# A four-layer transformer kernel: latent attention rearranged, spread rows in two terms, one token-sum product

## The chip, the cores and the metric

One core of a Trainium2 chip. The engines are TensorE (PE, matrix products, with its weight loads PEld), VectorE (DVE), ScalarE (ACT), GpSimd (POOL) and SyncE (SP, which here only issues DMAs); they run side by side and meet at semaphores. The metric is the device time of one execution in microseconds (us), the median over the runs. Views of a profiled execution give times from the start of its span.

## The reference

Two blocks of two layers each on 256 tokens of width 1024, all in float32. First block: RMS norm, a mixer of grouped-query and dilated attention, MLP; then latent attention (MLA), MLP. Second block: a mixer of mLSTM and forgetting attention, convolution FFN; then a state-space mixer (SSM) beside pooling, convolution FFN, with layer norms. What the change touches:

```python
def mla_attention(xn, w_down, q_norm_g, kv_norm_g, w_uq, w_ukv, cos, sin):
    h = xn @ w_down
    c_q, c_kv, k_r = jnp.split(h, [256, 256 + 128], axis=-1)
    q = (rms_norm(c_q, q_norm_g) @ w_uq).reshape(b, s, 16, 64 + 32)
    q_n, q_r = q[..., :64], apply_rope(q[..., 64:], cos[:, None, :], sin[:, None, :])
    k_r = apply_rope(k_r, cos, sin)
    kv = (rms_norm(c_kv, kv_norm_g) @ w_ukv).reshape(b, s, 16, 64 + 64)
    logits = (einsum("bqhd,bkhd->bhqk", q_n, kv[..., :64]) + einsum("bqhr,bkr->bhqk", q_r, k_r)) * scale
    return einsum("bhqk,bkhd->bqhd", softmax(logits), kv[..., 64:])

# forgetting attention: F is one row of 256 tokens per head (8 heads), added along the keys
logits = einsum("bhqd,bhkd->bhqk", q, k) * scale + F[..., :, None] - F[..., None, :]
# mLSTM: a row per head (4 heads) weights the scores; 1 / max(|den|, exp(-m)) and the head norm scale its output
# SSM: a cumulated decay row per head (8 heads), exp(a_cs[l] - a_cs[s]), weights the scores
# every norm: the sum of squares over the 1024 features, for each token
```

## The kernel before

**Weights and products.** The weights stream from memory as 185 chunks of 128 × 2048 numbers: SP starts a DMA into one of three `raw` buffers, ACT rounds the chunk to f32r, a shorter float that PE takes in one pass (`cut`, L1278, into one of four `w_hi` slots, after `chunk_used` says that PE has left it), and POOL subtracts the rounded from the raw chunk (L2741, four instructions of 128 × 512, into `w_lo`). PE forms each product in three f32r terms, high·high, high·low, low·high (`three`, L297 to L299). Products of two plain f32 tiles run as two records on PE. Results stand in eight banks, taken in turn (`claim`); a bank is taken again when an engine has drained it, so a bank's drain can hold PE at its next claim. Each engine runs a program of its own in the order written; nothing is reordered.

**First chunk.** `high_products(..., True)` (L630) multiplies w_hi with xs_hi, then with xs_lo; `low_products` (L636) follows with w_lo and xs_hi. ACT's order there is cut(0), four `high_pair`, then squares for the first norm mixed with cut(1) and cut(2).

**Token sums.** Before each of the five norms of this kind ACT squares eight tiles in pairs, DVE adds the pairs up to one tile of 128 × 512 (two halves of 256 tokens), and `token_sums(i)` (L603) sums over partitions with a product by a table of ones: two f32 products, one for each half, and for i = 0, 2, 4 small ones that give the sums as columns.

**MLA** works in steps of two heads. PE: `c_step(p)` issues the scores of pair p (L767, `pair_scores`), later the turns (transposes, L787) of pair p − 1 and the value products (L798) of pair p − 2, and in between projects what comes next: `uq(n)` queries, `kn(n)` keys, `c_values(n)` values, later the output projection `c_out` (`first_half`). DVE: `queries(n)` (L2386, L2387) and `keys(n)` (L2395, L2396) drain the projections, `pair_maxima` (L2279, L2282) takes row maxima, `pair_probs` (L2293, L2295) divides by the sums, `pair_low` (L1849) takes what rounding left of the output, `add_half` adds halves of the output projection. ACT: `pair_exps` (L1336), `pair_copies` of the turned probabilities (L1355), `pair_high` (L1360), the drain of the values (L1632), and the cuts of chunks ahead. Before the steps PE issues uq(0) to uq(3), kn(0), kn(1), c_values(0).

**Rows spread over partitions.** A row of 256 numbers (one head's) is brought to 128 partitions by a product whose weights are a column of the identity, broadcast: `mH` (L1006, four heads, K = 4 rows of `rowsE`), `mR` (L1040, four, behind the semaphore `m_factors`), the forget gates as an added term in `pair_scores("F", ...)` (L773, sixteen, K = 64) and the decays (L1150, eight, K = 8 rows of `rowsO`). They are plain f32 products.

**mLSTM and forgetting stage.** PE: gates, `ev_mv`, `ev_qk`, mLSTM scores with mH, `ev_mo` with `numerators` (L1014 to L1022), the values `ev_fv`, numerators(2) and (3), two `fox_tile`s, then four steps of two forgetting heads with `factors()` in step 1. DVE drains the values (L2549) and then gates the heads (`gated_head`, L2536); L2451 and L2455 are among the row operations before.

**SSM stage.** PE: `od_pool`, `dt`, four tiles of `od_xbc`; behind the third `o_cols` (turned rows) and decays(0), (1). DVE: four taps of a convolution per tile, and only after the last of them the drain of `o_cols` (L2653); then arguments, ACT's exponentials, DVE's weights (L2673), and PE's `outputs` (L1180).

## Time and profile before

| | |
|---|---|
| median of 3 runs | 1211.06 us (1210.66 to 1213.13) |
| the profiled execution | 1211.06 us; its span 1209.3 us |
| granted TensorE clock, mean | 0.998 |
| PE, PEld busy | 97%, 85% of the span |
| DVE, ACT, POOL busy | 49%, 56%, 78% |
| weight chunks, bytes moved | 185 of 1024 KB, 208.50 MB at a mean of 172 GB/s |

A row of a timeline gives the start, the duration (from the first start to the last end where several instructions are drawn together, with their count), the engine, line and operation, what it writes and reads, and in brackets the idle time before it and who ended it. A matmul record's end is modelled, so records overlap.

### The profile page before, as it was taken

The page shows a single profiled execution, that of the slowest core. Times are in us where ns is not written, and L with a number is a line of the kernel's source. Part 1 is how long each engine was busy: PE and PEld are TensorE (multiplying, and loading weights), DVE is VectorE, ACT ScalarE, POOL GpSimd, SP SyncE. Part 2 cuts the span into 40 slices and gives each one's busy share as a digit, 9 for nine tenths or more (in the row PEclk, how much of TensorE's full clock was granted, in tenths as well). Part 3 has the DMA queues.
Part 4 walks back from the last instruction along what each step waited for, and adds up shares of the span by engine and source line. Part 5 has one row for each costly group of instructions (what it writes and reads, how often), then busy time and mean ns, then how long its engine had stood idle before and what let it go on. Part 6 is the DMA issues. An engine that isn't in the chain of part 4 may idle for free.

```text
span 1209.3 us, 19396 instructions
## 1 busy us (share of the span) xinstructions
PE 1175.0 (97%) x7328; PEld 1029.9 (85%) x7328; DVE 598.1 (49%) x1142; ACT 678.4 (56%) x944; POOL 939.1 (78%) x746
## 2 busy tenths in 40 slices
PE   6999999999989999999999999999999999999997
PEld 6888988888968998888898888888887988888885
DVE  4754354211585244221372746777405575777602
ACT  5664555353665554435446556676536665767631
POOL 6856879889933879988888545999897974999894
PEclk9999999999999999999999999999999999999999
DMA  8743545545531445554655233565564642565551
GB/s 313 225 158 124 172 143 209 193 155 187 196 105 59 152 147 211 199 174 175 217 175 174 105 140 131 200 232 205 174 209 140 220 164 72 208 219 198 203 180 35
DMA packets 33273, 208.50 MB, mean 172 GB/s; under 512 B 3448, under 2 KB 7672, under 8 KB 8744
## 3 DMA queue, kind: packets, MB, share of 16 engines
q1 hardware_dynamic: 29728, 198.17, 46.7%
q10 hardware_dynamic: 3464, 9.19, 2.3%
q8 instruction: 58, 0.95, 0.3%
q14 instruction: 23, 0.19, 0.0%
HBM read 206.29 MB, written 1.59 MB: 172 GB/s over the span
## 4 chain that ended last, share of the span: by engine, by line
POOL 56%; issue 21%; PE 21%; DVE 1%; POOLq 0%; DVEq 0%; ACT 0%
POOL w_lo L2741 56%; PE bank L401 6%; PE bank L297 3%; PE bank L299 3%; PE bank L298 3%; PE bank L403 3%; PE bank L358 0%; PE bank L1150 0%; PE bank L361 0%; DVE arena L2643 0%; PE bank L1180 0%; POOLq L2738 0%; PE bank L1230 0%; PE bank L1250 0%; PE bank L466 0%
## 5 line engine op out<-in xcount | busy, mean ns | idle before, releaser
L2741 POOL TENSOR_TENSOR w_lo<-raw,w_hi 128x512 fp32r<-128x512 f32 x740 | 936.4, 1305 | 252.2 <-ACT w_hi L1278 252.0
L1278 ACT ACTIVATE w_hi<-raw 128x2048 fp32r<-128x2048 f32 x185 | 352.3, 1911 | 159.8 <-DMA raw<-stream 72.0
L401 PE MATMUL bank<-xs,w_hi 128*128 128x512 f32 x960 | 339.4, 399 | 0.0
L403 PE MATMUL bank<-xs,w_lo 128*128 128x256 f32 x960 | 269.6, 281 | 0.0
L401 PEld LDWEIGHTS bank<-xs,w_hi 128*128 128x128 f32 x960 | 180.4, 188 | 44.8
L403 PEld LDWEIGHTS bank<-xs,w_lo 128*128 128x128 f32 x960 | 181.4, 189 | 0.0
L586 PE MATMUL bank<-hT,w_hi 128*128 128x512 f32 x512 | 181.0, 399 | 0.0
L297 PE MATMUL bank<-xs,w_hi 128*128 128x256 f32 x576 | 165.6, 288 | 3.5 <-POOL w_lo L2741 1.2
L298 PE MATMUL bank<-xs,w_hi 128*128 128x256 f32 x576 | 162.9, 283 | 0.0
L299 PE MATMUL bank<-xs,w_lo 128*128 128x256 f32 x576 | 162.9, 283 | 0.0
L588 PE MATMUL bank<-hT,w_lo 128*128 128x256 f32 x512 | 143.8, 281 | 0.0
L297 PEld LDWEIGHTS bank<-xs,w_hi 128*128 128x128 f32 x576 | 110.3, 191 | 8.7 <-issue 6.3
L586 PEld LDWEIGHTS bank<-hT,w_hi 128*128 128x128 f32 x512 | 96.2, 188 | 24.1
L2126 DVE TENSOR_REDUCE tb<-bank 128x256 f32<-128x512 f32 x128 | 82.3, 684 | 62.4 <-PE bank L403 56.3
L298 PEld LDWEIGHTS bank<-xs,w_hi 128*128 128x128 f32 x576 | 110.4, 192 | 0.1
L299 PEld LDWEIGHTS bank<-xs,w_lo 128*128 128x128 f32 x576 | 110.4, 192 | 0.0
L2180 DVE SCALAR_TENSOR_TENSOR bank<-tb,par,bank 128x254 f32<-128x254 f32 (+1 forms) x176 | 85.9, 488 | 40.5 <-ACT bank L1485 35.9
L588 PEld LDWEIGHTS bank<-hT,w_lo 128*128 128x128 f32 x512 | 96.7, 189 | 0.0
L297 PE MATMUL bank<-w_hi,hT 128*128 128x512 f32 x228 | 89.8, 394 | 0.0
L298 PE MATMUL bank<-w_lo,hT 128*128 128x512 f32 x228 | 88.8, 390 | 0.0
L299 PE MATMUL bank<-w_hi,hT 128*128 128x512 f32 x228 | 88.8, 389 | 0.0
L1895 DVE TENSOR_TENSOR tb<-bank,rstd 128x256 f32<-128x256 f32 x16 | 6.7, 421 | 133.6 <-PE bank L588 133.6
(345 smaller groups left out, 1687.4 us busy)
## 6 DMA issues: line engine op xcount, KB each, us to landing
raw<-stream SPq DMA_DIRECT2D x185, 1024.0 KB, 4.9
arena<-ln_rows ACTq DMA_DIRECT2D x5, 1024.0 KB, 5.0
arena<-vec_scratch ACTq DMA_DIRECT2D x8, 256.0 KB, 6.3
con<-consts SPq DMA_DIRECT2D x1, 1288.0 KB
h<-x SPq DMA_DIRECT2D x2, 512.0 KB, 7.7
out<-h SPq DMA_DIRECT2D x4, 256.0 KB, 2.4
con<-pool_mat ACTq DMA_DIRECT2D x1, 768.0 KB, 6.3
vec_scratch<-vec_row ACTq DMA_DIRECT2D x1, 512.0 KB
```

The costliest lines, as they stand in the source:

```text
L297: mm(out, lh, rh, start=start, stop=False, skip_group_check=True)
L298: mm(out, lh, rl, start=False, stop=False, skip_group_check=True)
L299: return mm(out, ll, rh, start=False, stop=stop, skip_group_check=True)
L401: mm(o[j][:, :], hi[:, k, s], xs[:, k, :, :].rearrange("p a t -> p (a t)"), start=(k == tiles_in[0]), stop=False, skip_group_check=True)
L403: last = mm(o[j][:, 0:T], lo[:, k, s], xs_hi[:, k, :], start=False, stop=(k == tiles_in[-1]), skip_group_check=True)
L586: mm(o[j][:, :].rearrange("p (a t) -> p a t", a=2), hi[:, u, s], hT[:, :, k, :], start=(k == 0), stop=False, skip_group_check=True)
L588: last = mm(o[j][:, 0:T], lo[:, u, s], hT_hi[:, k, :], start=False, stop=(k == kt - 1), skip_group_check=True)
L1278: af(w_hi[:, c % CUT].rearrange("p a b -> p (a b)"), raw[:, c % RAW, :], ACT.Copy)\
L1895: v.tensor_tensor(rest_of, part[:, T:2 * T], r_bc, ALU.mult)
L2126: ins = v.tensor_reduce(tb[:, i % 2, j * T:(j + 1) * T], o[:, :].rearrange("p (a t) -> p t a", a=2), AX.X, ALU.add)
L2180: ins = v.scalar_tensor_tensor(t[:, j, tap:T], u[:, j, 0:T - tap], pc("fcw", 132 * layer + 44 * (2 - tap) + ti), t[:, j, tap:T], ALU.mult, ...
L2741: ins = nc.gpsimd.tensor_tensor(w_lo[:, slot_c].rearrange("p a b -> p (a b)")[:, part], raw[:, slot_r, part], w_hi[:, slot_c].rearrange("p ...
```

## The change

Five edits. (1) MLA: on PE uq(0), uq(1), kn(0), kn(1), uq(2), uq(3); c_values(1) ahead of the turns of pair 0; on DVE keys ahead of the later queries, keys(3) after the maxima of step 1, in steps 3 to 5 the low parts after the maxima, `add_half` later; on ACT one cut behind the exponentials of step 0. (2) For i ≥ 1 DVE adds the two halves of the summed squares, and `token_sums` makes one product instead of two. (3) The first chunk is multiplied in the order hi·hi, lo·hi, hi·lo, and cut(1), cut(2) stand earlier in ACT's order. (4) Rows that are spread are kept in two f32r terms on 36 or 40 partitions (`two_terms`: the rounded row from partition 0, what is left of it from partition 32), and the weights are columns of a new table `one_of` (ones where the partition modulo 32 is the column), copied once from new constants and placed last in memory. The buffers for the terms lie in parts of hT. PE waits for `gate_rows_ready` before the first fox tile and for `decay_rows_ready` before the first decays. (5) The drain of `o_cols` comes ahead of the fourth tap.

```diff
-                for j in range(2):
-                    last = mm(o[:, 0:T], ones, squares[:, j * T:(j + 1) * T], start=(j == 0), stop=(j == 1))
+                parts = 2 if i == 0 else 1
+                for j in range(parts):
+                    last = mm(o[:, 0:T], ones, squares[:, j * T:(j + 1) * T], start=(j == 0), stop=(j == parts - 1))
...
-                    for src, ready in ((xs_hi, "xs_hi"), (xs_lo, "xs_ready")):
+                    for src, weights, ready in ((xs_hi, w_hi, "xs_hi"), (xs_hi, w_lo, None), (xs_lo, w_hi, "xs_ready")):
+                        if ready is None:
+                            pe.wait_ge(S("w_lo_ready"), c + 1)
...
+                if p == 1:
+                    c_values(1)
                 if 1 <= p <= 8:
                     pair_turns("C", p - 1, 16)
                 if p == 0:
                     kn(2)
                     kn(3)
-                elif p == 1:
-                    c_values(1)
-                elif p < 6:
+                elif 2 <= p < 6:
                     uq(p + 2)
...
-            for n in range(4):
-                uq(n)
+            uq(0)
+            uq(1)
             kn(0)
             kn(1)
+            uq(2)
+            uq(3)
             c_values(0)
...
-                filled(mm(o[:, 0:T], eye[0:4, i:i + 1].to_broadcast([4, P]), rowsE[0:4, 2, :], start=True, stop=True),
+                filled(mm(o[:, 0:T], one_of[0:36, i:i + 1].to_broadcast([36, P]), head_rows[0:36], start=True, stop=True),
...
+            pe.wait_ge(S("gate_rows_ready"), 1)
...
-                                lambda i: (half(eye, i)[:, 64 * (i % 2) + 4 + i:64 * (i % 2) + 5 + i].to_broadcast([64, P]),
-                                           half(rowsE, i)[:, 1, :]))
+                                lambda i: (half(one_of, i)[:, 4 + i:5 + i].to_broadcast([64, P]), half(gate_rows, i)))
...
-                filled(mm(o[:, 0:T], eye[0:8, i:i + 1].to_broadcast([8, P]), rowsO[0:8, 1, :], start=True, stop=True),
+                if i == 0:
+                    pe.wait_ge(S("decay_rows_ready"), 1)
+                filled(mm(o[:, 0:T], one_of[0:40, i:i + 1].to_broadcast([40, P]), decay_rows[0:40], start=True, stop=True),
...
-            cut(START["c_ukv"] + AHEAD)
             for p in range(11):
...
-                if p == 1:
+                if p == 0:
+                    cut(START["c_ukv"] + AHEAD)
+                elif p == 1:
...
-                    v.tensor_tensor(squares, sums[:, :], squares, ALU.add).then_inc(S("squares_summed"), 1)
+                    link(v.tensor_tensor(squares, sums[:, :], squares, ALU.add))
+                    v.tensor_tensor(squares[:, 0:T], squares[:, 0:T], squares[:, T:2 * T], ALU.add).then_inc(S("squares_summed"), 1)
...
             queries(0)
-            queries(1)
             dve.wait_ge(S("c_factors"), 1)
             keys(0)
-            queries(2)
             keys(1)
-            queries(3)
+            for n in range(1, 4):
+                queries(n)
             for p in range(11):
-                if p >= 3:
+                if p >= 6:
                     pair_low("C", p - 3, (xo_hi, xo_lo), 0)
                 if p < 8:
                     pair_maxima("C", p, 16, lambda i: None, lambda i: q_col)
                 if p == 0:
                     keys(2)
+                elif p == 1:
+                    keys(3)
+                elif 3 <= p < 6:
+                    pair_low("C", p - 3, (xo_hi, xo_lo), 0)
+                if p < 8:
+                    pair_probs("C", p, 16)
+                if 2 <= p < 6:
+                    queries(p + 2)
...
+            def two_terms(dst, src, n):
+
+                link(v.tensor_copy(dst[0:n], src[0:n]))
+                return v.tensor_tensor(dst[32:32 + n], src[0:n], dst[0:n].bitcast(F32), ALU.subtract)
...
+            link(v.tensor_copy(one_of[:, :], cc("pick", 16)))
+            link(v.memset(split_rows.bitcast(F32), 0.0))
...
+            link(two_terms(head_rows, H_, 4))
             v.engine_nop().then_inc(S("rows_ready"), 1)
...
+            link(two_terms(gate_rows, G, 12))
+            v.tensor_copy(gate_rows[64:128], gate_rows[0:64]).then_inc(S("gate_rows_ready"), 1)
             gated_head(2)
             gated_head(3)
...
-                    v.reciprocal(VAR, VAR).then_inc(S("m_factors"), 1)
+                    link(v.reciprocal(VAR, VAR))
+                    two_terms(root_rows, rowsE[:, 5, :], 4).then_inc(S("m_factors"), 1)
...
+                if i == 3:
+                    o = full(dve, "o_cols")
...
+                    evacuated(dve, "o_cols")
                 o = full(dve, ("od_xbc", i))
...
+                if i == 0:
+                    link(v.memset(decay_rows[0:64].bitcast(F32), 0.0))
+                    two_terms(decay_rows, AR, 8).then_inc(S("decay_rows_ready"), 1)
```

## Rows read from the trace of the kernel before

**Rows 1.** The page: busy time, share of the span and instructions of each engine.
```profile
PE 1175.0 (97%) x7328; PEld 1029.9 (85%) x7328; DVE 598.1 (49%) x1142; ACT 678.4 (56%) x944; POOL 939.1 (78%) x746
```

**Rows 2.** PE's waits over the span: us in total, times, longest us.
```profile
PE bank L297 <- POOL w_lo L2741: 1.2, 2, 0.7
```

**Rows 3.** Windows of MLA: us, then busy us per engine, clock, DMA share, GB/s.
```profile
330.40:368.53 38.13, 31.59 (x196) 24.82 (x194) 31.32 (x71) 26.76 (x70) 11.88 (x10) 1.00 0.27 96
346.87:352.10 5.23, 5.23 (x38) 4.32 (x36) 3.45 (x8) 3.23 (x6) 2.20 (x2) 1.00 0.00 0
364.63:368.53 3.90, 2.00 (x11) 1.47 (x9) 3.02 (x8) 2.67 (x9) 0.00 (x0) 1.00 0.00 0
368.53:385.87 17.34, 17.34 (x137) 15.81 (x137) 10.01 (x21) 10.85 (x23) 6.25 (x6) 1.00 0.18 62
```

**Rows 4.** Timeline of DVE in MLA (start us, us, engine, line, operation).
```profile
326.74 0.36 DVE L2386 TENSOR_TENSOR arena<-bank,con 128x256 f32<-128x256 f32 x1
...
333.12 0.69 DVE L2279 TENSOR_REDUCE small<-bank 128x2 f32<-128x512 f32 x1
...
336.39 0.69 DVE L2295 TENSOR_TENSOR arena<-bank,small 128x512 f32<-128x512 f32 x1
...
350.20 0.42 DVE L1849 TENSOR_TENSOR hT<-bank,hT 128x256 fp32r<-128x256 f32 x1 [1.37 <-ACT hT L1360]
```

**Rows 5.** Timeline of ACT in the first step of MLA.
```profile
332.72 1.90 ACT L1278 ACTIVATE w_hi<-raw 128x2048 fp32r<-128x2048 f32 x1
334.52 0.52 ACT L1336 ACTIVATE bank<-bank,small 128x256 f32<-128x256 f32 x1
```

**Rows 6.** Timeline of PE: the token sums of the third norm.
```profile
312.42 1.02 PE L603 MATMUL bank<-tb,con 128*128 128x256 f32 x4
```

**Rows 7.** Timelines of PE and POOL: the first chunk.
```profile
10.07 6.74 PE L630 MATMUL bank<-xs,w_hi 128*128 128x256 f32 x32 [10.07 <-ACT xs L1298]
...
7.69 4.97 POOL L2741 TENSOR_TENSOR w_lo<-raw,w_hi 128x512 fp32r<-128x512 f32 x4 [7.24 <-ACT w_hi L1278]
```

**Rows 8.** Groups of PE by line: busy us, mean ns, idle; one timeline row last.
```profile
L1006 PE MATMUL bank<-arena,con 4*128 4x256 f32 x8 | 2.8, 426 | 0.0
L1040 PE MATMUL bank<-arena,con 4*128 4x256 f32 x8 | 2.0, 387 | 0.0
L773 PE MATMUL bank<-arena,con 64*128 64x256 f32 x32 | 4.2, 376 | 0.0
L1150 PE MATMUL bank<-arena,con 8*128 8x256 f32 x16 | 4.5, 399 | 0.0
...
L299 PE MATMUL bank<-xs,w_lo 128*128 128x256 f32 x576 | 162.9, 283 | 0.0
...
18.56 4.00 PE L636 MATMUL bank<-xs,w_hi 128*128 128x256 f32 x32
```

**Rows 9.** Timelines of DVE, POOL and PE in the mLSTM and forgetting stage.
```profile
605.23 0.41 DVE L2451 TENSOR_TENSOR arena<-arena 12x256 f32<-12x256 f32 x1
...
608.76 1.40 DVE L2455 TENSOR_TENSOR arena<-arena 4x256 f32<-4x256 f32 x1
...
605.66 5.66 POOL L2741 TENSOR_TENSOR w_lo<-raw,w_hi 128x512 fp32r<-128x512 f32 x4 [0.60 <-ACT w_hi L1278]
...
658.47 1.41 DVE L2549 SCALAR_TENSOR_TENSOR arena<-bank,small,arena 128x512 f32<-128x512 f32 x2 [8.12 <-PE bank L299]
...
660.52 5.04 POOL L2741 TENSOR_TENSOR w_lo<-raw,w_hi 128x512 fp32r<-128x512 f32 x4 [0.44 <-ACT w_hi L1278]
...
661.04 0.38 PE L1022 MATMUL bank<-arena,con 128*4 128x128 f32 x2
...
675.08 1.73 DVE L2579 RECIPROCAL arena<-arena 4x256 f32<-4x256 f32 x1
```

**Rows 10.** SSM stage: PE's wait for a bank, and a DVE timeline row.
```profile
PE bank L297 <- DVE small L2653: 1.2, 1, 1.2
...
990.37 1.02 DVE L2673 TENSOR_TENSOR arena<-arena 128x384 f32<-128x384 f32 x2
```

More of the change, by code:

```diff
@@ L148, in build @@
         xm_hi, xm_lo = hT_hi[:, 28:32, :], hT_hi[:, 4:8, :]
+        split_rows, decay_rows = hT_hi[:, 12:15, :], hT_lo[:, 30, :]
+        gate_rows, head_rows, root_rows = (split_rows[:, n, :] for n in range(3))
         xf_hi, xf_lo = hT_lo[:, 0:4, :], hT_hi[:, 24:28, :]
@@ L601, in token_sums @@
                 pe.wait_ge(S("squares_summed"), i + 1)
-                for j in range(2):
-                    last = mm(o[:, 0:T], ones, squares[:, j * T:(j + 1) * T], start=(j == 0), stop=(j == 1))
+                parts = 2 if i == 0 else 1
+                for j in range(parts):
+                    last = mm(o[:, 0:T], ones, squares[:, j * T:(j + 1) * T], start=(j == 0), stop=(j == parts - 1))
                 if i in (0, 2, 4):
                     for t in range(TT):
-                        for j in range(2):
+                        for j in range(parts):
                             last = mm(o[:, T + t:T + t + 1], squares[:, j * T + t * P:j * T + (t + 1) * P], ones[:, 0:1],
-                                      start=(j == 0), stop=(j == 1))
+                                      start=(j == 0), stop=(j == parts - 1))
                 filled(last, ("ssq", i))
@@ L1039, in factors @@
                     for j in range(2):
-                        last = mm(o[:, j * T:(j + 1) * T], eye[0:4, 2 * n + j:2 * n + j + 1].to_broadcast([4, P]),
-                                  rowsE[0:4, 5, :], start=True, stop=True)
+                        last = mm(o[:, j * T:(j + 1) * T], one_of[0:36, 2 * n + j:2 * n + j + 1].to_broadcast([36, P]),
+                                  root_rows[0:36], start=True, stop=True)
                     filled(last, ("mR", n))
@@ L1865, in add_squares @@
                     link(v.tensor_tensor(sums[:, :], sums[:, :], squares, ALU.add))
-                else:
-                    v.tensor_tensor(squares, sums[:, :], squares, ALU.add).then_inc(S("squares_summed"), 1)
+                elif i == 0:
+                    v.tensor_tensor(squares, sums[:, :], squares, ALU.add).then_inc(S("squares_summed"), 1)
+                else:
+                    link(v.tensor_tensor(squares, sums[:, :], squares, ALU.add))
+                    v.tensor_tensor(squares[:, 0:T], squares[:, 0:T], squares[:, T:2 * T], ALU.add).then_inc(S("squares_summed"), 1)
             def residual_rms(keys, i, g, scaled):
@@ L2637, in _ @@
             for i in range(4):
+                if i == 3:
+                    o = full(dve, "o_cols")
+                    oc = o[:, 0:32].rearrange("p (s w e) -> p s w e", s=2, w=2)
+                    link(v.tensor_scalar(small[:, 24:40].rearrange("p (s e) -> p s e", s=2), oc[:, :, 1, :], -1.0, None, ALU.mult))
+                    drained(v.tensor_copy(small[:, 42:58].rearrange("p (s e) -> p s e", s=2), oc[:, :, 0, :]), "o_cols")
+                    evacuated(dve, "o_cols")
                 o = full(dve, ("od_xbc", i))
@@ L2848, in shape_tables @@
     put("sel", sel)
+    put("pick", (p[:, None] % 32 == np.arange(16)[None, :]).astype(f))
     off = np.arange(512) - 255
```

38 lines of the change are left out of this document (14 added, 24 removed).

## The prediction

> **What bounds the kernel now.** The page first. By the busy time of each engine [rows 1], TensorE (PE) works 1175.0 of 1209.3 us; the next, POOL, has 78%, and VectorE (DVE) and ScalarE (ACT) about half. Then PE's waits over the whole span: only 1.2 us stand against w_lo, the low weights that POOL subtracts [rows 2], so the weights stream ahead of PE, and time is gained only by taking products off PE or closing its gaps. The widest stretch with gaps is the latent attention (MLA): in 330.40–368.53 PE is busy 31.59 of 38.13 us, while one of its steps can run without a gap in 5.23, and the stretch behind it, 368.53–385.87, has none [rows 3]. The clock stands at 1.00 in all of them, so a us of PE work is the same everywhere behind the first 16 us.
>
> **1. MLA.** What holds PE is the chain S (scores) → maxima → exponentials → probabilities → T (turns), passing through DVE twice. *The first step.* From 326.74 on DVE does today queries(0), queries(1), keys(0), ...; a queries is two ops of some 0.36 (0.70 to 0.78 in all), a keys two ops over 512 columns, as the 0.69 of the probabilities (1.45 in all) [rows 4]. The new order is queries(0), keys(0), keys(1), queries(1): .70 + 2 × 1.45 + .78 behind 326.74 put the start of S(0), which takes over the bank of uq(1), at 331.15 (today 330.41). But then DVE goes to the maxima at once, where it did queries(2), keys(1), queries(3) before: maxima(0) begin at 332.75 against 333.12. On ACT the weight cut of 1.90 us at 332.72, which now stands ahead of the exponentials of step 0 (334.52) [rows 5], moves behind them. Probabilities(0), today two of 0.69 from 336.39 [rows 4] to 338.0, end at 337.6. PE waits for them today with nothing to do (two waits, 1.6 us); c_values(1), six products of .23 and a fill, 1.47 us, now lies in that hole.
> *Steps 1 to 6.* Keys(3) move behind maxima(1); S(2) takes the bank that kn(3) leaves, which I put free at 340.65: PE stands some 2.6 us there (today S(2) starts at 340.00). The rest of step 2 is some 4.95 us: S(3) at 345.6, today 346.87. From there a step is 5.23 us with no gap if DVE keeps up. Its work per step (maxima, probabilities, low parts, queries) sums to 4.7, and pair_low, which at 350.20 waits 1.37 us for ACT with the maxima queued behind it [rows 4], now comes after them. So S(6) at 345.6 + 3 × 5.23 = 361.3, and the first output product 1.83 later, 363.1, against 368.53: today S(6) starts in the window 364.63–368.53, where PE is busy only 2.00 of 3.90 us [rows 3], waiting for the low part of step 0. Saved: **5.4**. Bounds: −0.7 if only the later start stays, 8.8 if all products of the stretch (29.35 us by their issue) ran without a gap.
>
> **2. Token sums.** For the four later norms DVE adds the halves of the squares and PE makes one 256-column f32 product fewer. Four records take 1.02 us at 312.42 [rows 6], two go: about 0.43 with the fill left. DVE's extra add of 0.42 is covered in three (its sums end 134.4, 308.8 and 413.9; PE comes at 138.7, 312.4 and 418.8). In the fourth (588.96 against 589.67) it is covered too, but one of the two waits for w_lo [rows 2] lies some 30 us behind it, where POOL's subtractions leave no slack, and takes the gain back. Sum **1.3**; bounds 0.4 (the adds become late) and 1.7.
>
> **3. First chunk.** The 32 products at 10.07 end at 16.81, half of them before xs_lo is needed; POOL has w_lo at 7.69 + 4.97 = 12.66 [rows 7], before the middle third starts (about 13.5). The same products in another order, no new wait: **0**, ±0.3. If POOL were later than 13.5, its lateness would be lost whole.
>
> **4. Rows in two terms.** Spreading a row over 128 partitions is today a true f32 product: two records each. PE's busy time [rows 8]: mH 2.8 (4 products), mR 2.0 (4), forget gates 4.2 (16), decays 4.5 (8). Now each is one f32r product, with K up from 4 or 8 to 36 or 40. Such a product takes 0.28 alone (mean 283 ns), and 32 back to back take 4.00, 0.125 each [rows 8]: mH 4 × .28 leaves **1.7** saved; mR .28 + 3 × .12 = .64 leaves 1.4; gates, four pairs of steps at .64, leave 1.6; decays, at .40 a pair instead of 1.12, save .72 a pair. Bounds: nothing, if the wide K were slow; nothing shown speaks for it, since the .28 belongs to K = 128.
> The terms cost DVE ops. Head rows: two of .4, in a DVE hole of 623.3–626.5. The table and the clearing (128 × 768): in the hole 598.3–603.9, while POOL subtracts. Root rows: two more ops, .75, behind the reciprocal at 675.08 + 1.73 = 676.81 [rows 9], so the factors come at 677.56, PE is there at about 676.4: mR's 1.4 and the .8 of gates 0 and 1 shrink to **+0.5**. Gates 2 and 3: **+0.8**. Gate rows: a copy, a subtraction and a copy of 64 rows behind the second value op (658.47, two with 1.41 in all), and PE waits for them after numerators(3), whose second pair ends about 661.4 [rows 9]. The values end at 659.88. What a DVE op that reads and writes only SBUF costs depends on POOL: one of 12 × 256 takes 0.41 at 605.23, one of 4 × 256 takes 1.40 at 608.76, while POOL subtracts from 605.66 on [rows 9]. Three at .45 end at 661.25, no loss; three at 1.40 at 664.1, 2.7 lost. POOL begins its next subtraction at 660.52 [rows 9], so the first op runs at .45 and the other two beside POOL; I take .9 for each, the middle of the two prices: 662.2, and PE loses **1.0**. The fox tiles, and all behind them on PE, stand still for it; the heads' gating on DVE behind it has till some 667.
> The Trainium skill (SBUF — State Buffer, "Who interferes with whom") has GpSimd and a VectorE op with two SBUF inputs lock one shared port, the loser waiting for the whole instruction; the pair .41 and 1.40 agrees. By that rule each such op could lose one POOL instruction, a quarter of the 5.66 us; what that makes of the time is rival D.
>
> **5. SSM stage.** Decays (0, 1): +.72. The drain of o_cols moves ahead of the fourth tap, which ends PE's wait of 1.2 us for that bank [rows 10]: +1.3 with the restart. Decays (2, 3) and (4, 5): +.72 each, but outputs(4) then wait for their weights, whose last DVE op is at 990.37 (1.02 for two) [rows 10]: −.2. Decays (6, 7): 0, the same wait. Clearing and splitting decay_rows (three DVE ops after tap 0) is done far ahead of PE. Sum **3.3**; bounds 1.0 (the weights' chain decides from decays (2, 3) on) and 4.0.
>
> **6. Constants.** 16 more columns, 8 of now 1296 KB, and buffers shifted by 64 bytes: 0.
>
> Sum: 1.3 + 5.4 + 1.7 − 1.0 + 0.5 + 0.8 + 3.3 = 12.0 us. The profiled execution took 1211.06 us (span 1209.3 and 1.76 around it), which is also the median of the runs: **1199.1**.
>
> **Rivals.**
> *A. MLA stays chained to DVE:* keys(3), put ahead of probabilities(1), and the later S(0) hand back what the order gains, and of 5.4 only .5 is left. For it: DVE is busy 31.32 of the 38.13 us [rows 3]. Against: the step at 346.87 has DVE busy 3.45 of 5.23. 1204.0. Chance 0.17.
> *B. Nothing is handed back:* gate and root rows come in time (+1.0, +1.7), DVE gives MLA 2 us more, and the fourth token sum counts (.4 more, with .3 in SSM): 12.0 + 5.4, 1193.7. For it: PE is the bound in nearly every stretch; against: the waits worked out above. 0.10.
> *C. The spread products gain nothing*, the change of that part not doing what it says, since in f32r 36 or 40 rows cost what two f32 passes do: 5.4 + 1.3 + 1.3 − 1.0 = 7.0: 1204.1. For it: nothing shown; against: [rows 8]. 0.08.
> *D. Slower: DVE's SBUF-only ops stand behind POOL's* in each chain that sets PE's end (maxima's and reciprocals' small ops in MLA, gate, root and decay rows), at 1.40 − .41 = 1.0 each [rows 9]. From the 13th such loss that PE waits for, the change is slower; 16 give 1215.1. For it: POOL is busy 78%. Against: in MLA POOL has 11.88 of 38.13 us, and only about six of the added ops lie before a wait. 0.04.
> The forecast itself: 0.61.
>
> **How the numbers follow.** The likeliest case's own range is 1196.5 to 1201.5 (MLA 4 to 7, gate rows 0 to 2.7). The range reaches over A and C on the one side and to the edge of B on the other: 1194 to 1205.5. 0.2% is 2.4 us, about what two measurements of this kernel must differ by to be told apart: the forecast, A, B and C are all faster by more than that. Within it, 0.07: A and C together (1204.1 + 4.9 = 1209.0) or D with ten losses, taken off the forecast's neighbours; slower, 0.05, is D and what I don't see. Faster: 0.88.
>
> **What would show it.** PE's time from the first MLA score to the first output product: 32 us (32.0 from 331.15 to 363.1); a wait ahead of S(2) and hardly any from S(3) to S(6). The waits on turns (L787) and the 1.9 us ahead of the first output product gone. The spread products at one record of .28. A new PE wait of about 1 us between numerators(3) and the first fox tile, and one of some .9 at the factors. No wait for o_cols's bank. The prediction is wrong if MLA saves under 3 or over 8 us, if an SBUF-only DVE op makes PE wait over 2 us at one place, or if the first chunk's end moves by more than .3.

## The result and the profile after

The changed kernel took 1206.89 us in the median of 12 runs (1205.26 to 1213.75), the kernel before, beside it, 1211.45 (1210.48 to 1213.19): a ratio of 0.9971, 95% interval 0.9957 to 0.9984. It is faster, by 4.6 us of the median where 12.0 were forecast, and outside the stated range of 1194.0 to 1205.5. Its times are also wider apart: four of the twelve lie at 1211.4 and above, and none of the kernel before lies more than 2.8 us above its lowest.

The profiled execution took 1205.38 us (span 1203.6), the second shortest of the twelve and 5.68 less than the one before. Its engines, from the page (against [rows 1]):

```profile
PE 1167.9 (97%) x7280; PEld 1023.1 (85%) x7280; DVE 609.0 (51%) x1156; ACT 678.6 (56%) x944; POOL 940.7 (78%) x746
```

PE has 7.1 us less work and 48 records fewer. To see where the rest went, both traces are cut where PE finishes the last product of a weight chunk, and the stretches between are set against each other (us):

| Stretch, to the end of PE's work on | before | after | saved | forecast |
|---|---|---|---|---|
| the first chunk | 18.73 | 17.19 | 1.53 | 0 |
| first attention and its output projection | 102.04 | 101.60 | 0.44 | 0 |
| MLP 1, with a token sum | 183.18 | 182.79 | 0.39 | 0.43 |
| MLA's first projection, with a token sum | 16.14 | 15.26 | 0.88 | 0.43 |
| MLA to the first chunk of its output projection | 55.29 | 54.06 | 1.23 | 5.4 |
| the other three chunks of that | 25.50 | 25.29 | 0.21 | 0 |
| MLP 2, with a token sum | 183.21 | 182.78 | 0.43 | 0.43 |
| gates, first values, with a token sum | 18.39 | 18.36 | 0.03 | 0 |
| mLSTM and forgetting stage, to its output | 127.97 | 126.70 | 1.27 | 2.0 |
| FFN 1 up | 129.00 | 128.99 | 0.01 | 0 |
| FFN 1 down (11 chunks) | 60.32 | 62.02 | −1.70 | 0 |
| SSM stage, to its output | 92.52 | 89.83 | 2.69 | 3.3 |
| FFN 2 up | 129.04 | 129.05 | −0.01 | 0 |
| FFN 2 down (11 chunks) | 59.85 | 61.59 | −1.74 | 0 |

The sum is 5.66. Three entries make the miss: MLA gave 1.23 of 5.4, and the two FFN down projections, which the change does not touch, became 3.4 us longer together.

**The down projections.** Their products move a weight tile of 128 × 512 past a stationary tile of hT. Groups of PE by line, two of the kernel before and then after:

```profile
L297 PE MATMUL bank<-w_hi,hT 128*128 128x512 f32 x228 | 89.8, 394 | 0.0
L299 PE MATMUL bank<-w_hi,hT 128*128 128x512 f32 x228 | 88.8, 389 | 0.0
...
L300 PE MATMUL bank<-w_hi,hT 128*128 128x512 f32 x228 | 90.9, 399 | 0.2 <-ACT tb L1354 0.2
L302 PE MATMUL bank<-w_hi,hT 128*128 128x512 f32 x228 | 89.9, 394 | 0.0
...
L1016 PE MATMUL bank<-hT,one_of 36*128 36x256 f32 x4 | 1.5, 381 | 0.0
L1050 PE MATMUL bank<-hT,one_of 36*128 36x256 f32 x4 | 0.7, 294 | 1.2 <-issue 1.2
L781 PE MATMUL bank<-hT,one_of 64*128 64x256 f32 x16 | 2.4, 370 | 0.0
L1163 PE MATMUL bank<-hT,one_of 40*128 40x256 f32 x8 | 2.0, 327 | 0.0
```

The records took 394 and 389 ns before and take 399 and 394 now; in the trace one product followed the last by 0.227 us, now by 0.233. There are 24 in a chunk, and 22 chunks: 528 × 0.0067 = 3.5 us. The other four lines answer to [rows 8]: one record for a product where there were two, whatever K is; the busy time fell from 2.8, 2.0, 4.2 and 4.5 to 1.5, 0.7, 2.4 and 2.0.

**MLA.** PE's waits over the span, after (us in total, times, longest):

```profile
PE bank L775 <- DVEq L2416: 3.2, 1, 3.2
PE bank L806 <- DVE hT L2623: 1.6, 1, 1.6
PE bank L775 <- DVEq L2406: 1.6, 1, 1.6
...
PE bank L1050 <- issue: 1.2, 1, 1.2
...
PE bank L300 <- DVE hT L2575: 0.6, 1, 0.6
```

The forecast wait ahead of S(2) (L775) is there, 3.2 us instead of 2.6, and S(0) waits 1.6 for the bank of uq(1). Outside MLA, the last two rows are the forecast waits for the factors (L1050) and for the gate rows (L300 behind L2575), and L806 stands for the value products of the forgetting heads. Gone are the waits on turns, the 1.9 us ahead of the first output product, and the 1.2 us for the drain of o_cols [rows 10]. Windows of MLA after (columns as in [rows 3]; the last but two is the granted clock):

```profile
336.43:339.67 3.24, 0.01 (x2) 0.03 (x1) 3.10 (x6) 2.62 (x9) 3.24 (x4) 1.00 0.00 0
340.54:343.95 3.41, 3.41 (x15) 2.87 (x13) 2.47 (x6) 2.24 (x7) 0.11 (x1) 0.50 0.62 190
343.95:364.24 20.29, 20.21 (x139) 16.27 (x137) 16.89 (x41) 14.87 (x41) 4.99 (x4) 1.00 0.18 72
```

The first line is the wait: PE stands still for 3.24 us while POOL subtracts the whole time. In the second, just behind it, the clock is 0.50, that is 1.2 instead of 2.4 GHz, and half of that work's 3.41 us, 1.7, is lost. The third shows the rest of the forecast come true: from there to the first output product PE is busy 20.21 of 20.29 us. What made the head of the stage late is seen in the timelines of DVE (two rows of the kernel before, then after) and POOL:

```profile
322.59 0.91 DVE L2379 TENSOR_TENSOR arena<-arena 128x256 f32<-128x256 f32 x1
323.54 1.41 DVE L2380 TENSOR_TENSOR arena<-arena,rstd 128x256 f32<-128x256 f32 x1
...
319.55 1.61 DVE L2396 TENSOR_TENSOR arena<-arena 128x256 f32<-128x256 f32 x1
321.19 1.40 DVE L2397 TENSOR_TENSOR arena<-arena,rstd 128x256 f32<-128x256 f32 x1
...
336.27 0.73 DVE L2299 TENSOR_TENSOR small<-small 128x2 f32<-128x2 f32 x1
...
337.63 0.58 DVE L2299 TENSOR_TENSOR small<-small 128x2 f32<-128x2 f32 x1
...
335.72 4.93 POOL L2772 TENSOR_TENSOR w_lo<-raw,w_hi 128x512 fp32r<-128x512 f32 x4 [5.74 <-ACT w_hi L1291]
```

L2396 and L2397 (L2379 and L2380 before) add and scale the rotated keys, ahead of DVE's first queries; they read and write only SBUF. So do the two small L2299 of maxima(1), which take 0.16 us where POOL is quiet; here POOL subtracts beside them, in the very chunk whose cut the change moved behind the exponentials of step 0.

### The profile page after: what moved, and what is told of

The parts are those of the page before. It is cut to its first block, busy times and chain, and to the rows that moved or that the text cites. A ratio compares the mean times of both kernels' runs of the same rounds, so it can differ in the third digit from the quotient of the medians.

```text
span 1203.6 us, 19314 instructions
## 1 busy us (share of the span) xinstructions
PE 1167.9 (97%) x7280; PEld 1023.1 (85%) x7280; DVE 609.0 (51%) x1156; ACT 678.6 (56%) x944; POOL 940.7 (78%) x746
## 4 chain that ended last, share of the span: by engine, by line
POOL 56%; issue 21%; PE 21%; DVE 1%; ACT 0%; POOLq 0%; DVEq 0%; ACTq 0%
POOL w_lo L2772 56%; PE bank L404 6%; PE bank L300 3%; PE bank L406 3%; PE bank L302 3%; PE bank L301 3%; PE bank L361 0%; PE bank L364 0%; POOLq L2769 0%; PE bank L1193 0%; PE bank L1243 0%; ACT w_hi L1291 0%; PE bank L1219 0%; PE bank L1263 0%; PE bank L469 0%
## 5 line engine op out<-in xcount | busy, mean ns | idle before, releaser
L300 PE MATMUL bank<-xs,w_hi 128*128 128x256 f32 x576 | 165.7, 288 | 3.0 <-POOL w_lo L2772 1.3
L300 PEld LDWEIGHTS bank<-xs,w_hi 128*128 128x128 f32 x576 | 110.3, 191 | 6.9 <-issue 3.1
L300 PE MATMUL bank<-w_hi,hT 128*128 128x512 f32 x228 | 90.9, 399 | 0.2 <-ACT tb L1354 0.2
```

The costliest lines, as they stand in the source:

```text
L300: mm(out, lh, rh, start=start, stop=False, skip_group_check=True)
```

## The experiments

Theory A: the constants' 64 bytes moved hT, and its place sets the pace of the products with hT as weights (the other operand, w_hi or w_lo, is allocated ahead of the constants and does not move). Theory S: DVE's SBUF-only ops are held by POOL's subtractions, which delays MLA's head and widens the times. Theory P: MLA's new order makes PE pause in one piece, the clock falls behind the pause, and this makes the long executions.

| Kernel | median, us (lowest to highest, runs) | ratio to before (95%) |
|---|---|---|
| e1: 64 bytes more | 1207.13 (1203.57 to 1215.46, 12) | 0.9965 (0.9946 to 0.9984) |
| e2: before, 64 bytes | 1214.86 (1213.32 to 1216.98, 11) | 1.0025 (1.0016 to 1.0034) |
| e3: MLA as before | 1209.31 (1208.17 to 1219.17, 11) | 0.9993 (0.9977 to 1.0009) |
| e4: two cuts later | 1204.76 (1203.84 to 1207.80, 5) | 0.9955 (0.9942 to 0.9968) |
| e5: POOL quiet at the scaling | 1208.08 (1206.90 to 1210.31, 9) | 0.9972 (0.9962 to 0.9981) |
| e6: constants not grown | 1204.23 (1202.85 to 1206.11, 6) | 0.9937 (0.9926 to 0.9949) |
| e7: e5 and e6 | 1205.45 (1202.30 to 1208.09, 6) | 0.9949 (0.9935 to 0.9963) |
| e8: one token sum as before | 1205.69 (1205.24 to 1209.62, 5) | 0.9951 (0.9938 to 0.9964) |
| e9: e6 and cuts placed anew | 1202.72 (1202.33 to 1204.18, 5) | 0.9932 (0.9919 to 0.9944) |
| e10: before, that token sum alone | 1212.42 (1211.16 to 1214.16, 11) | 1.0007 (0.9998 to 1.0016) |
| e11: the changed kernel | 1205.97 (1204.90 to 1211.23, 8) | 0.9965 (0.9952 to 0.9977) |
| e12: e9, first chunk as before | 1203.37 (1203.11 to 1204.51, 5) | 0.9936 (0.9922 to 0.9949) |

### The place of hT: e1, e2, e6

```diff
# e1 (on the changed kernel); e2 (on the kernel before) likewise, without "pick"
-          ... ("sel", 16), ("pick", 16)]
+          ... ("sel", 16), ("pick", 16), ("pad", 16)]
# e6 (on the changed kernel): "pick" taken out of the constants
-            link(v.tensor_copy(one_of[:, :], cc("pick", 16)))
+            link(v.tensor_tensor(one_of[:, :], eye[:, 0:16], eye[:, 32:48], ALU.add))
+            for n in (64, 96):
+                link(v.tensor_tensor(one_of[:, :], one_of[:, :].bitcast(F32), eye[:, n:n + 16], ALU.add))
```

> The changed kernel with 16 more unused columns of constants, so that what lies behind them stands 128 bytes further than before instead of 64. Theory A (the place of hT in memory sets the pace of the products whose weights are tiles of hT): the 22 chunks of the two convolution FFNs' down projections take 5.44 us again and not 5.60, the output projections of attention 0.120 a product again and not 0.1175: some 3.5 us less and 0.7 more, 2.8 us faster than the changed kernel, 1202.6 in its undisturbed executions. Rival B (something else in the changed program slows these products): 5.60 stays, and the time does not move.

> The kernel before with 16 unused columns of constants and nothing else of the change. Theory A (place of hT): 5.60 us a chunk in the 22 chunks of the FFNs' down projections and 0.1175 a product in the attention's output projections: about 2.8 us slower than before, 1214. Rival B: as before, 1211.

> The changed kernel with its table one_of built by three small DVE additions from the identity's columns instead of copied from 16 new columns of constants: the constants do not grow, and hT, the arena and all between stand where they stood before the change. Theory A (place of hT): the FFNs' down projections take 5.44 us a chunk again, 60.3 and 59.9 us in all instead of 62.0 and 61.6; attention's output projections lose 0.3 each: 2.9 us faster, 1202.5 to 1203 in undisturbed executions. Rival (the pace follows from the shift modulo something that this does not restore, or from the changed instructions): no change. Theory S has no word on it: the long executions stay.

e2 is the kernel before with nothing but 16 unused columns, and it is 2.9 us slower, by the medians and by the lowest times. Groups of PE by line in e2:

```profile
L297 PE MATMUL bank<-w_hi,hT 128*128 128x512 f32 x228 | 90.9, 399 | 0.0
L299 PE MATMUL bank<-w_hi,hT 128*128 128x512 f32 x228 | 89.9, 394 | 0.0
```

and in e6:

```profile
L302 PE MATMUL bank<-w_hi,hT 128*128 128x512 f32 x228 | 88.8, 389 | 0.0
```

By the same cut as in the table, FFN 1 and 2 down take 62.02 and 61.60 us in e2, 60.33 and 59.85 in e6, as before the change. Theory A holds: the shift alone brings the loss and its absence takes it away, and the constants' growth cost 3.4 us there. It gave a little back, since products that move a tile of hT became faster: 33.1 instead of 33.4 us for the first attention's four chunks of output projection and what lies beside them (e2, after), again 33.4 in e6. The profiled execution of e2 has one more loss, 1.9 us in the mLSTM stage at half clock, which is no part of this. The expectation of e1 failed: at 128 bytes the down projections stay at 62.04 and 61.60, so it is not every second step of 64 that counts. Something else moved there: each MLP takes 182.2 instead of 182.8 us by the table's cut, its gain lying in the down products, which move a tile of hT; e1's lowest time is 1.7 us under the changed kernel's. Which places are good stays open; only the old one and two others were measured.

### MLA: e3, e4, e5, e7, e9

```diff
# e3 (on the changed kernel): MLA's three orders (PE, ACT, DVE) as in the kernel before, among them
-            uq(0)
-            uq(1)
+            for n in range(4):
+                uq(n)
             kn(0)
             kn(1)
-            uq(2)
-            uq(3)
             c_values(0)
...
# e4 (on the changed kernel)
-                if p == 0:
-                    cut(START["c_ukv"] + AHEAD)
-                elif p == 1:
+                if p == 1:
                     c_values(1)
                 elif p == 2:
+                    cut(START["c_ukv"] + AHEAD)
+                elif p == 4:
                     cut(START["c_uq1"] + AHEAD)
# e5 (on the changed kernel): the cut of c_uq1 from ahead of c_mean to behind the copies of kr,
# c_out 0, 1, 2 in steps 2, 4, 5
-            cut(START["c_down"] + 2 + AHEAD)
             act.wait_ge(S("c_mean"), 1)
...
             af(kv2[0:64, :, 1, :], over(kr[0:64, :], 8), ACT.Copy).then_inc(S("kr_ready"), 1)
+            cut(START["c_down"] + 2 + AHEAD)
# e9 (on e6): that cut between the wait for kr_summed and the copies
             act.wait_ge(S("kr_summed"), 1)
+            cut(START["c_down"] + 2 + AHEAD)
...
                 elif p == 2:
+                    cut(START["c_uq0"] + AHEAD)
+                    cut(START["c_ukv"] + AHEAD)
+                elif p == 4:
                     cut(START["c_uq1"] + AHEAD)
```

> The changed kernel with the latent attention in the order of before (PE, ACT, DVE); the rest of the change stays. Theory P (the new order makes PE pause for 3.2 us in one piece, the clock falls behind it, in some executions for several stretches of 3.4 us): no stretch at half clock in the latent attention, no execution 6 to 8 us above the others, and 1.3 us slower than the undisturbed executions of the changed kernel, 1206.7, every execution within 3 us. Rival Q (the slow executions come from elsewhere, as the forgetting stage's new wait): the long executions stay, and the undisturbed ones are 1.3 us slower. Rival R (the order saves the 5.4 us that were forecast, and the profiled execution hides it): 5 us slower.

e3 is 2.4 us slower than the changed kernel by the medians and 2.9 by the lowest times, and MLA takes 56.47 us by the table's cut, 2.4 more than after: that is what MLA's new order saves, not 5.4. For the clock the profiles agree with Theory P: of the four with the old order (before, e2, e3, e10) none has half clock in MLA, of the ten with the new order all but e4 and e11 have it at PE's pause ahead of S(2) or, in e1, S(0). A pause is not the whole cause, though. e11 is the changed kernel again, with the same pause of 3.24 us and the clock at 1.00 behind it; timeline of PE in e11, S(2) and S(3):

```profile
340.69 1.97 PE L775 MATMUL bank<-arena 128*128 128x256 f32 x8 [3.24 <-DVEq L2416]
...
345.88 1.99 PE L775 MATMUL bank<-arena 128*128 128x256 f32 x8
```

From S(2) to S(3) it takes 5.19 us where the profile after, at half clock, takes 6.87, and MLA 52.60 by the table's cut, 1.5 less than after and 2.7 less than before. And in the mLSTM stage the clock falls in e2, too, where PE does not wait ahead of it. For the long executions Theory P fails: e3 has one too, at 1219.17, 11.0 us above its lowest (and three more at 1211.4 to 1212.1), in the old order.

> The changed kernel with two weight cuts of ACT later in the latent attention (that of step 0 in step 2, that of step 2 in step 4), so that POOL does not subtract while DVE takes the maxima of step 1. Theory C (POOL's subtraction delays the two small ops of maxima(1), 0.73 and 0.58 us against 0.16, and with them the keys(3) on whose bank PE waits): both take 0.16, PE's wait ahead of S(2) is 2.2 us and not 3.2, and if the clock then does not fall another 1.7 us are saved: 1.0 to 2.7 us faster than the undisturbed executions of the changed kernel, and fewer long executions. Rival (the small ops are slow for another reason, or PE's wait hangs on something else): no change.

Timelines of DVE and PE in e4:

```profile
336.78 0.16 DVE L2299 TENSOR_TENSOR small<-small 128x2 f32<-128x2 f32 x1
...
337.58 0.16 DVE L2299 TENSOR_TENSOR small<-small 128x2 f32<-128x2 f32 x1
...
339.18 1.97 PE L775 MATMUL bank<-arena 128*128 128x256 f32 x8 [2.24 <-DVEq L2416]
```

and a window of it, from S(2) to the first output product:

```profile
339.18:362.51 23.33, 22.82 (x152) 18.62 (x153) 20.84 (x49) 20.02 (x51) 9.97 (x8) 1.00 0.13 46
```

With POOL quiet both small ops take 0.16, PE waits 2.24 instead of 3.2 us, and the clock stays at 1.00. MLA takes 51.96 us by the table's cut, 2.1 less than after, as expected (1.0 to 2.7). But against e11, whose clock stays up as well, it is 0.6 less: 1.5 of the 2.1 are the clock, and that the later cuts keep it up is not shown.

> The changed kernel with ACT's cuts around the latent attention later, in the same order: the chunk of c_uq1 behind the copies of the rotated keys, those of c_out 0, 1 and 2 in steps 2, 4 and 5. POOL then does not subtract while DVE scales the rotated keys (two products of SBUF tiles ahead of everything that the attention needs) nor in maxima(1). Theory S (these SBUF-only products are held by POOL's unbroken run of subtractions, in the profiled execution of the first experiment one of them for 10.31 us, and that makes the long executions): both take about 0.42 us, so 2.2 us less, maxima(1) 1.1 less, the clock does not fall in the latent attention (1.7 less); every execution within 4 us of the fastest; 1201 to 1203 in the undisturbed ones. Rival (the long executions come from the clock alone or from another stage): they stay, at 1211 and above.

Timelines of DVE, ACT and PE in e5:

```profile
320.17 0.43 DVE L2397 TENSOR_TENSOR arena<-arena 128x256 f32<-128x256 f32 x1
320.63 0.42 DVE L2398 TENSOR_TENSOR arena<-arena,rstd 128x256 f32<-128x256 f32 x1
...
362.34 1.92 ACT L1291 ACTIVATE w_hi<-raw 128x2048 fp32r<-128x2048 f32 x1
364.14 0.40 ACT L1373 ACTIVATE hT<-bank 128x256 fp32r<-128x256 f32 x1
...
365.22 0.35 PE L300 MATMUL bank<-hT,w_hi 128*128 128x256 f32 x1 [2.52 <-issue]
```

The scaling takes 0.85 us instead of 3.0, as Theory S has it, and no execution is over 3.5 us above the lowest. But the time missed its expectation by 5 us, in the main by the experiment's own edit: the cut that I put into step 5 keeps ACT busy until 364.26, the high part of the last input behind it is late, and PE waits 2.52 us ahead of the output projection, with half clock after it. The clock also falls at S(2) (338.18), against the expectation. MLA takes 56.05 us by the table's cut, 2.0 more than after.

> The two edits of the experiments e5 (cuts later) and e6 (constants not grown) together in the changed kernel. Theories A and S together: 1198 to 1200, all executions within 4 us: the two gains add, as one lies in the FFNs and one in the latent attention. Rival (either theory wrong): only the other's gain, 1202 or so.

e7 carries the same misplaced cut: its lowest times (1202.30, 1202.34) show e6's gain and little more, and the median is 1.2 above e6. The sum that I expected did not come.

> The changed kernel with constants not grown (as e6) and the cuts placed anew: that of the c_uq1 chunk behind DVE's scaling of the rotated keys, those of c_out 0 and 1 in step 2, of c_out 2 in step 4, so that no cut stands ahead of step 6 and POOL is quiet at the scaling, at maxima(0) and at maxima(1). Theories A and S: the scaling takes 0.43 and 0.42 us, maxima's small ops 0.16; no wait of PE ahead of the output products; 1199 to 1202, no execution above 1206. PE's wait ahead of S(2), some 2.4 us, stays, since DVE works without a gap up to the probabilities of step 1, and the clock may fall there once. Rival (the FFNs' pace or DVE's waits hang on something else): 1203 or more.

Timelines of DVE and PE in e9:

```profile
319.90 0.42 DVE L2396 TENSOR_TENSOR arena<-arena 128x256 f32<-128x256 f32 x1
320.36 0.43 DVE L2397 TENSOR_TENSOR arena<-arena,rstd 128x256 f32<-128x256 f32 x1
...
337.26 3.58 PE L775 MATMUL bank<-arena 128*128 128x256 f32 x8 [2.24 <-DVEq L2416]
...
364.17 0.36 PE L300 MATMUL bank<-hT,w_hi 128*128 128x256 f32 x1 [1.27 <-POOL w_lo L2774]
```

It has the lowest median of this study, 8.5 us below the kernel before and 3.3 below the changed one, both measured beside it (1211.26, 1205.97), just over the upper end of what I expected, and its five times lie within 1.9 us; its ratio cannot be told from those of e6 and e12. Behind the end of MLA's first projection S(0) starts 1.7 and S(2) 2.8 us earlier than after: this is what quiet POOL gains at the head. But MLA takes 53.83 us by the table's cut, only 0.2 less than after. The pause ahead of S(2) and the half clock behind it stay, and PE waits 0.81 us ahead of S(5) and 1.27 ahead of the output projection. The last row names POOL's w_lo, but the low weights of this chunk were there at 351.33; what came last is the low part of pair 3, DVE's L1863 at 363.59 to 364.01. So nearly all of e9's lead over the changed kernel is that of the constants, as in e6.

### The long executions: e1's profile, e8, e10, e11

```diff
# e8 (on the changed kernel; DVE's addition for i == 2 left out likewise)
-                parts = 2 if i == 0 else 1
+                parts = 2 if i in (0, 2) else 1
# e10 (on the kernel before; DVE's addition for i == 2 added likewise)
-                for j in range(2):
+                parts = 1 if i == 2 else 2
+                for j in range(parts):
```

The profiled execution of e1 was a long one, 1212.6 us. Its timelines of DVE, POOL and PE:

```profile
319.59 10.31 DVE L2396 TENSOR_TENSOR arena<-arena 128x256 f32<-128x256 f32 x1
329.93 0.42 DVE L2397 TENSOR_TENSOR arena<-arena,rstd 128x256 f32<-128x256 f32 x1
...
315.91 13.70 POOL L2772 TENSOR_TENSOR w_lo<-raw,w_hi 128x512 fp32r<-128x512 f32 x11
...
336.81 3.75 PE L775 MATMUL bank<-arena 128*128 128x256 f32 x8 [9.33 <-DVEq L2406]
```

and a window of it:

```profile
330.82:341.06 10.24, 4.25 (x12) 3.57 (x13) 8.31 (x16) 6.41 (x7) 0.00 (x0) 0.50 0.26 99
```

One addition of 128 × 256 numbers lasts 10.31 us: it ends 0.3 us after POOL's unbroken row of eleven subtractions does. MLA's first scores wait 9.33 us behind it, and from within the wait on the clock is at half. MLA takes 61.70 us here, 7.6 more than after, which is the whole excess of this execution over that one (7.2). It is one of the prediction's signs of being wrong: an SBUF-only op that makes PE wait over 2 us at one place.

> The changed kernel with the token sum ahead of the latent attention made as before (two products over both halves, no extra addition on DVE); the other token sums stay changed. Theory S with the moment as its cause (without 0.88 us of PE work there, DVE's scaling of the rotated keys begins at the very boundary of two POOL subtractions and is held): that product takes 0.9 us as before, no execution above 1210, 0.1 to 0.9 us slower than the undisturbed executions of the changed kernel. Rival (the moment does not matter, the new order of the attention makes the long executions): they stay, and the time is 0.9 slower.

> The kernel before with one edit of the change alone: one product in the token sum ahead of the latent attention (and DVE's addition for it). Theory S with the moment as cause (PE is there 0.88 us earlier, so DVE's scaling of the rotated keys meets the boundary of two POOL subtractions): that product takes 1.6 us or more instead of 0.9, the saved 0.88 us are lost again (1210.5 to 1212 in undisturbed executions), and some executions are 4 us and more above the rest, which the kernel before does not show. Rival (the long executions come with the attention's new order): all within 3.5 us, 0.9 us faster than before.

> The changed kernel as it is, beside the two others of this call. Theory S (a DVE product of SBUF tiles ahead of the latent attention waits behind POOL's unbroken subtractions, one turn or many): about a third of the executions 6 us and more above the lowest, as in its first twelve; in the profiled execution that product takes 1.6 us in a short execution and near 10 us in a long one. Rival (a long execution has another cause): a long profiled execution shows that product at 1.6 us or less.

Timeline of DVE in e8:

```profile
321.13 0.91 DVE L2396 TENSOR_TENSOR arena<-arena 128x256 f32<-128x256 f32 x1
```

and in e10:

```profile
321.62 1.63 DVE L2383 TENSOR_TENSOR arena<-arena 128x256 f32<-128x256 f32 x1
```

The moment decides between 0.9 and 1.6: with PE's 0.88 us left in ahead of MLA (before, e2, e8) the addition begins 0.58 us ahead of POOL's next instruction, in the middle of one, and takes 0.91 to 0.93; without them it begins 0.02 to 0.06 us ahead and takes 1.60 to 1.65 in every trace with POOL unbroken but e1's. So that token sum's saving is lost again: e10 is not faster than the kernel before (1.0007), and e8, with 0.88 us more work, is as fast as the changed kernel (lowest 1205.24 against 1205.26). But e10 shows no long execution in 11, against my expectation; e11 has one in 8 where I expected a third, and its profile is a short one (1.65), so it tells nothing of long ones. Counting executions 6 us and more above the lowest of their kernel: 9 of 65 where the addition takes 1.6 us or more in the profile (after, e1, e3, e4, e6, e10, e11), none of 25 where POOL is quiet (e5, e7, e9, e12), none in the kernel before. That the held addition makes a long execution is shown in one trace; that it makes all of them is not. All nine come from kernels with the grown constants (9 of 48), and e6 and e10, where the addition is held but the constants have not grown, show none in 17: a part played by the buffers' place is a rival that these runs do not separate. What lets the addition wait one turn or eight stays open; e1's began 0.05 us ahead of POOL's next instruction, like the short ones.

### The first chunk: e12

```diff
# e12 (on e9); cuts 1 and 2 of ACT at their old places likewise
-                    for src, weights, ready in ((xs_hi, w_hi, "xs_hi"), (xs_hi, w_lo, None), (xs_lo, w_hi, "xs_ready")):
+                    for src, ready in ((xs_hi, "xs_hi"), (xs_lo, "xs_ready")):
...
             high_products(START["ab_kv"], ("ab_kv", 0), True)
+            low_products(START["ab_kv"], ("ab_kv", 0))
```

> The kernel of the experiment e9 with the first chunk as before the change: products in the order hi by hi, hi by lo, lo by hi, and ACT's cuts 1 and 2 at their old places. Theory M (the new order takes nothing off PE; the 1.5 us that the profiled execution of the changed kernel gained in its first chunk are the moment at which the clock rose, 12.86 us against 16.16, which differs from execution to execution): the same time as e9 within 0.5 us, a ratio to before of 0.993 to 0.994, and the two products after the first chunk end between 17 and 19 us as in either order. Rival G (the new order lets the clock rise earlier on average): 0.8 to 1.5 us slower than e9, 1203.5 to 1204.2.

The medians differ by 0.65 us, between the two expectations, the ratios by 0.0004, well inside either interval: Theory M is not refuted, and an effect up to that size is not excluded. The profiles leave the same room: with the new order (ten) the clock rises between 12.85 and 15.89 us, 14.0 in the mean, with the old one (before, e2, e10, e12) between 13.92 and 16.16, 15.4 in the mean.

## Why the prediction was right or wrong, step by step

**6. Constants, 0: wrong, and the step that put the time out of the range.** The prediction put the shift by 64 bytes at nothing and gave no reason; the trace of one kernel cannot show what another address costs. It cost 3.4 us in the down projections and returned some 0.5 (0.3 in the first attention, 0.2 in MLA's output projection); e2 and e6 show both directions, and e6, without the shift, took 1204.23, inside the range.

**1. MLA, 5.4: wrong in size; 1.2 came.** Counted from DVE's first queries (326.74 in the forecast, 324.39 after), the late start of S(0) was right within 0.25 us (331.15 forecast, 331.40 so shifted), maxima(0) and probabilities(0) nearly as well. What failed: (a) DVE itself came to the queries 0.9 us later behind PE than before, 0.7 of it by the scaling's 1.61 and 1.40 us against 0.91 and 1.41; (b) S(2) was 1.4 later than forecast, of which the two small ops beside POOL are 1.0; (c) S(3) another 1.9, of which 1.7 are the half clock. Together 4.2. Part (c) is not in every execution: e11, without the half clock, saved 2.7 in MLA. And (a) is no matter of MLA's order: e3, with the old order, has the scaling at 1.60 and 1.40 too, and against it the new order saved 2.4. From the first score to the first output product PE took 35.2 us (329.05 to 364.24), where 32 was forecast. From S(3) on the forecast steps of 5.23 us came as written: S(3) at 346.54, S(6) at 362.17:

```profile
329.05 1.97 PE L775 MATMUL bank<-arena 128*128 128x256 f32 x8 [1.64 <-DVEq L2406]
...
339.67 2.91 PE L775 MATMUL bank<-arena 128*128 128x256 f32 x8 [3.23 <-DVEq L2416]
...
346.54 1.99 PE L775 MATMUL bank<-arena 128*128 128x256 f32 x8
...
362.17 1.99 PE L775 MATMUL bank<-arena 128*128 128x256 f32 x8
```

(timeline of PE, after). The mechanism of rival D, POOL beside SBUF-only ops, was right and stood in the wrong place of the text: I gave it 0.04 as a cause of "slower" and left it out of step 1's sum, though moving a cut to step 0 puts POOL's subtraction beside maxima(1). A's condition held in part: MLA stayed chained to DVE up to the probabilities of step 1. That the clock can fall at a long pause of PE was in no step.

**2. Token sums, 1.3: 1.73 on PE, just above the upper bound of 1.7.** I forgot that the third one's products for the columns halve too: 0.88 instead of 0.43. And that gain was lost again behind it, at the scaling (e8, e10); this loss stands in the table under MLA. The last one gave 0.03, as forecast.

**3. First chunk, 0: PE's products were as forecast, but its end moved by 1.53 in the profile, five times the ±0.3; that is when the clock rose.** Timeline of PE, after (against [rows 7]):

```profile
9.91 3.45 PE L636 MATMUL bank<-xs,w_hi 128*128 128x256 f32 x16 [9.91 <-ACT xs L1311]
13.19 2.08 PE L636 MATMUL bank<-xs,w_lo 128*128 128x256 f32 x16
15.11 2.08 PE L636 MATMUL bank<-xs,w_hi 128*128 128x256 f32 x16
```

No new wait; the second and third sixteen run at full clock, which was granted from 12.86 us, against 16.16 before; up to 12.86 PE had done the same in both, products of the same sixteen without a gap. In other executions with the new order it rose as late as 15.89 (e6), and in e12, with the old order, at 13.92. So the whole 1.5 us is not to be counted on; whether the new order brings the rise forward by some part of it stays open (e12).

**4. Rows in two terms: the savings on PE right for mH and nearly so for mR, gates and decays; one end of it given back.** mH 1.3 (ev_mo and values stretches) for 1.7. Gate rows lost 0.66 in the next stretch, for 1.0 (by the forecast's own times, 662.2 against 661.4, it would be 0.8); timeline of DVE, after (against [rows 9]):

```profile
653.40 0.43 DVE L2458 CAST hT<-arena 12x256 fp32r<-12x256 f32 x1
653.87 0.41 DVE L2459 TENSOR_TENSOR hT<-arena,hT 12x256 fp32r<-12x256 f32 x1
654.32 1.24 DVE L2575 CAST hT<-hT 64x256 fp32r<-64x256 f32 x1
```

The first two ran in POOL's pause; the third began 0.2 us after POOL did, at 654.12, and took 1.24. So the .9 forecast for each of the last two ops came right in their sum only (0.41 and 1.24). The Trainium skill (SBUF — State Buffer, "Who interferes with whom") lets a cast between SBUF tiles, too, block on GpSimd's instruction; the trace agrees with 1.24 against 0.43. By this rule of the Trainium skill the loser waits for the whole of the other's instruction; e1's addition took 10.31 us over eight of them, to the end of an unbroken row, and the measurement decides. Root rows and gates 0, 1 saved 0.63 for 0.5. Gates 2 and 3 saved nothing for 0.8: PE's wait for a DVE result at the value products (L806) grew from 0.7 to 1.6 us, a wait behind the gates that I had not looked at.

**5. SSM stage, 3.3: right in mechanism, 2.7 came.** Decays (0, 1) 0.53 for 0.72, the o_cols drain and decays (2, 3) 1.42 plus 0.63 for 2.0. Decays (4, 5) gave 0.52, and the next chunk took 0.57 back: PE waits there for DVE's weights (L1193, 0.56), which the forecast had priced at .2. The rest is 0.1.

Of the rivals, A came nearest for MLA, but in good part by D's mechanism; B is refuted by the table, C by the one record for each spread product. The range was missed by the constants and MLA together; the profiled gains in the first chunk and the first attention, forecast at 0, hid some of it.

## What to carry to other kernels

A change that grows one buffer moves all that lie behind it: time the old kernel with the bare shift before its other edits are judged, and keep a hot operand's address when a table can be derived instead of stored. Where POOL subtracts in an unbroken row, list DVE's ops that touch only SBUF on the path to PE's next product, and place POOL's work, through what releases it, away from them. Work taken off PE ahead of such a spot can be given back there, and at a pause of PE in one piece the clock fell in most profiles, so look at what is late next in the same line of the chain.

## What the runs showed of the hardware that was not expected

- A shift by 64 or 128 bytes of the buffer whose tiles serve as weights slowed 512-column f32r products from 0.227 to 0.233 us each, while 256-column products that move a tile of the same buffer went from 0.120 to 0.1175 at 64 bytes.
- A DVE addition that takes 0.42 us alone took 0.91 beside POOL's unbroken subtractions when it began in the middle of one, and 1.6 or, once, 10.31 when it began 0.02 to 0.06 us ahead of the next.
- The clock fell to 0.50 at pauses of PE of 2.2 to 3.2 us in MLA (9.3 in e1) in eight of ten profiled executions, and did not in e4 at one of 2.24 us and in e11 at one of 3.24.
